# Zeroing the rows of absent blocks in h: a shift gated per group of blocks, with three scaling instructions per k-tile

## The diff under test

A small tensor `seen_shift` holds, for each k-tile, the shift times the flag of the first block of each of three groups of blocks: 0-1, 2-3 and 4-7. The scaling activation of a tile is cut into one instruction per group, each with its own bias; the scale stays. The flags of blocks 0, 2 and 4 are 1 up to the core's own number, so on cores 4 to 7 all three are 1; on cores 2 and 3 the last is 0, and on cores 0 and 1 the last two are 0.

```diff
+SEEN = [(0, 2), (2, 4), (4, 8)]
...
+        seen_first = valid_sb[:, 0:2 * len(SEEN):2]
...
+        seen_shift = sb("seen_shift", [P, KD, len(SEEN)])
...
-                sa.activation(h_f32[:, k % 2, a:b], pair(3)[:, a:b], ACT.Identity, bias=mods[:, SHIFT1, k:k + 1],
-                              scale=mods[:, SCALE1, k:k + 1]).then_inc(h_scaled, 1)
+                for g, (first, last) in enumerate(SEEN):
+                    if a <= first * P < b:
+                        cols = slice(first * P, last * P)
+                        ins = sa.activation(h_f32[:, k % 2, cols], pair(3)[:, cols], ACT.Identity,
+                                            bias=seen_shift[:, k, g:g + 1], scale=mods[:, SCALE1, k:k + 1])
+                ins.then_inc(h_scaled, 1)
...
             def shift_tile(k):
-                ada_sum(ada_items.index((SHIFT1, k)), mods).then_inc(shift_made, 1)
+                link(ada_sum(ada_items.index((SHIFT1, k)), mods))
+                ve.tensor_scalar(seen_shift[:, k, :], seen_first, mods[:, SHIFT1, k:k + 1], None, ALU.mult).then_inc(shift_made, 1)
```

## The computation

```python
SEQ, D_MODEL, HEADS, D_FF = 1024, 1024, 8, 2816
def reference(x, c, ...):                       # one layer, float32
    cond = silu(c)
    sh1, sc1, g1, sh2, sc2, g2 = split(cond @ ada_w + ada_b, 6)
    h = rmsnorm(x, pre_mix_g) * (1.0 + sc1) + sh1
    q, f, i, g = split(h @ w_in, 4)
    q = silu(q); f = lb + (1 - lb) * sigmoid(f); k = 1 - f; v = i
    # per head, over all earlier tokens: S_t = f_t * S_(t-1) + k_t v_t ; o_t = q_t S_t
    o = rmsnorm(recurrence(q, f, k, v), gnorm_g) * silu(g)
    x = x + g1 * rmsnorm(o @ w_out, post_mix_g)
    h = rmsnorm(x, pre_ffn_g) * (1.0 + sc2) + sh2
    a, b = split(causal_dwconv(h @ w_up), 2)    # width 3
    return x + g2 * rmsnorm((silu(a) * b) @ w_down, post_ffn_g)
```

## Baseline

| what | value |
|---|---|
| median of 3 runs | 450.83 us (450.37 to 451.69) |
| the profiled execution, its own time | 450.25 us |
| its span, slowest core (core 1) | 448.5 us |
| spans of cores 0 to 7 | 448.0, 448.5, 446.5, 447.7, 431.7, 427.3, 445.7, 447.5 us |
| mean granted TensorE clock, cores 0 to 7 | 0.929, 0.920, 0.930, 0.930, 0.985, 0.989, 0.934, 0.937 |
| busy: PE, DVE, ACT, POOL | 416.4, 267.2, 150.4, 42.6 us |

### One profiled run, no edit

One profiled execution on the slowest core, in us unless ns is written; L12 is line 12 of the kernel. 1 busy time (PEld: TensorE's weight loads), 2 busy tenths in 40 slices (PEclk: granted clock), 3 DMA queues, 4 the chain that ended last, 5 costly groups with the idle time before them and its releaser, 6 DMA issues.

```text
span 448.5 us, 7077 instructions; the slowest of 8 cores (427.3 to 448.5 us)
## 1 busy us (share of the span) xinstructions
PE 416.4 (93%) x2838; PEld 386.3 (86%) x2838; DVE 267.2 (60%) x522; ACT 150.4 (34%) x254; POOL 42.6 (9%) x98
## 2 busy tenths in 40 slices
PE   0279999999999999999999999999889999999994
PEld 0158788999889998999999999999689999999993
DVE  1577767894199344642873623352547777777775
ACT  3664753333123220113101012210364443444343
POOL 6261222021002100000000000000000000000000
PEclk9988999999999999988888888888878899999998
DMA  8999747339227824596133110899944999999601
GB/s 230 322 324 297 255 136 232 105 88 252 89 60 232 242 85 142 161 289 211 49 96 95 50 49 0 246 315 341 342 143 116 313 342 328 316 312 322 229 1 47
DMA packets 26848, 87.48 MB, mean 195 GB/s; under 512 B 2752, under 2 KB 5952, under 8 KB 26816
## 3 DMA queue, kind: packets, MB, share of 16 engines
q1 hardware_dynamic: 22208, 70.00, 49.1%
q0 software_dynamic: 4608, 17.04, 12.5%
HBM read 86.50 MB, written 0.52 MB: 194 GB/s over the span
## 4 chain that ended last, share of the span: by engine, by line
PE 45%; issue 42%; DVE 5%; DMA 4%; SPq 2%; ACT 1%; POOL 0%; DVEq 0%; POOLq 0%; ACTq 0%
PE ps L1211 18%; PE ps L1175 16%; DMA x_sb<-x 4%; PE ps L1252 3%; DVE ada_first L786 3%; PE ps L1227 2%; PE ps L1155 2%; PE ps L1272 1%; DVE hT L820 1%; SPq L369 1%; PE ps L1270 1%; DVE w_split L811 0%; PE ps L1232 0%; PE ps L1276 0%; ACT w_split L511 0%
## 5 line engine op out<-in xcount | busy, mean ns | idle before, releaser
L1211 PE MATMUL ps<-w_split,hT 128*128 128x256 f32 x768 | 104.9, 297 | 0.0
L1211 PEld LDWEIGHTS ps<-w_split,hT 128*128 128x128 f32 x768 | 99.5, 206 | 0.6
L1175 PE MATMUL ps<-hT,w_split 128*128 128x512 f32 x384 | 94.0, 404 | 4.8 <-DVE hT L820 4.8
L1175 PEld LDWEIGHTS ps<-hT,w_split 128*128 128x128 f32 x384 | 73.7, 194 | 20.9 <-DVE hT L820 5.7
L1417 PEld LDWEIGHTS ps<-h,ffn_w 128*128 128x128 f32 x704 | 86.6, 200 | 3.2 <-issue 1.5
L1417 PE MATMUL ps<-h,ffn_w 128*128 128x130 f32 x704 | 87.1, 285 | 1.3 <-ACT h L704 1.3
L786 DVE SCALAR_TENSOR_TENSOR ada_raw<-ada_raw,cond 128x1040 f32<-128x1040 f32 x32 | 38.9, 1237 | 9.5 <-DMA ada_raw<-ada 9.5
L588 ACT ACTIVATE v_ring<-ps,vec 128x256 f32<-128x256 f32 x24 | 11.4, 475 | 78.5 <-PE ps L1211 78.5
L1427 PE MATMUL ps<-wd_split,act_split 128*128 128x512 f32 x132 | 35.2, 407 | 0.0
L719 ACT ACTIVATE conv<-ps,vec 128x128 f32<-128x128 f32 x44 | 20.2, 458 | 44.6 <-PE ps L1417 44.5
L488 POOL DMA_DIRECT2D ada_raw<-ada x32 | 18.0, 563 | 172.1 <-DVE ada_raw L786 172.1
(11 more groups left out here) (153 smaller groups left out, 446.5 us busy)
## 6 DMA issues: line engine op xcount, KB each, us to landing
ffn_w<-w_up SPq DMA_DIRECT2D x44, 512.0 KB, 7.2
ada_raw<-ada POOLq DMA_DIRECT2D x32, 520.0 KB, 5.5
ffn_w<-w_down SPq DMA_DIRECT2D x22, 512.0 KB, 8.7
ada_first<-ada SPq DMA_DIRECT2D x16, 520.0 KB, 10.6
x_sb<-x SPq DMA_DIRECT2D x8, 512.0 KB, 12.6
raw<-w_i SPq DMA_DIRECT2D x8, 512.0 KB, 5.3
raw<-w_q SPq DMA_DIRECT2D x8, 512.0 KB, 5.1
raw<-w_g SPq DMA_DIRECT2D x8, 512.0 KB, 6.5
```

Source lines behind the costliest of these rows:

```text
L1175: last = pe.matmul(ps[:, 2 * F_BANKS[h] + half, :], w_split[:, s, a, k * P:(k + 1) * P], hT[:, b, k, half * BANK:(half + 1) * BANK], start ...
L1211: last = pe.matmul(ps[:, bank, 0:2 * P], hT[:, a, k, tile * P:(tile + 1) * P], w_split[:, s, b, at_k:at_k + 2 * P], start=(k == 0 and m == ...
```

## Measured

New time over old: 1.0043, so close to no change.

The changed kernel takes 453.23 us (median of 15 runs) against 451.57 us for the kernel before, measured beside it; the ratio is 1.0043, with a 95% interval of 1.0033 to 1.0054, or about +1.9 us (1.5 to 2.4). In some executions of either kernel (up to 490 us) the cores of one die ran at a lower clock; every ratio here is taken over the undisturbed ones alone, so it is not exactly that of the two medians. The forecast was 452.6 us from a base of 450.83, that is +1.75 us.

What follows compares the result with a forecast made beforehand. PE, busy nine tenths or more after the start stage, was taken as the bound, so delays there move everything. 0.56 + 0.2 + 0.69 + 0.3 = about 1.75 us took 450.8 to 452.6 us, range 446.5 to 454.3.

Steps and rivals of the forecast that it cites:

- Where it acts: Start stage, where tiles of x are made for PE: a delay moves everything behind it, no later stage gives it back.
- The price of the split: ACT, per tile: three scaling activations instead of one, 0.345 us fixed and 0.84 ns a column, cost 0.69 us more.
- Slack between tiles: Steady part of the start stage: about 0.3 us of slack swallows part of each added 0.69 us.
- Behind the table load: Start stage, where PE waited 1.07 us for DVE behind ACT's table load: the whole 0.69 us is exposed.
- The beginning: First two tiles, where DVE is the chain: each exposes 0.28 us for its linked multiply, 0.56 us together.
- The clock: Die 0: zero rows lighten matmuls; clock staying 1.00 from 192 us could give about 435 us; chance of over 0.3% faster 0.17.

Runs made afterwards that it cites:

- all flags one: Changed kernel with the shift multiplied by ones instead of the flags, so rows of absent blocks keep the shift; ratio 1.0043 against the kernel before.

## Review

### Why the prediction was right, and which of its terms were off

**The main cause.** The change costs 1.9 us because it lengthens two chains of the start stage, where PE still waits for its tiles. The three scaling activations take 1.69 us per tile instead of 1.21; alone they made the kernel slower by a ratio of 1.0028 (1.0016 to 1.0040). The multiply on DVE alone gave 1.0018 (1.0008 to 1.0028). That is about 1.3 and 0.8 us, and together, within these intervals, the measured 1.0043 (1.0033 to 1.0054).

**Where it acts: right.** The forecast put the cost in the start stage, where tiles are made for PE, and had nothing behind it give it back. On core 2 the last tile of that stage leaves its mark at PE's first transpose of keys, 75.81 us before and 78.76 after, 2.95 us later (0.8 us of this is only that x was normalised later in that run, the fourth block at 17.95 us and not at 17.12); the projections of q began 2.95 us later too (183.40 and 186.35 us). PE is busy without a gap in between (107.00 of the 107 us from 76 to 183, in both), so nothing could be made up.

**The price of the split: mis-sized.** It was put at 0.69 us, from two single activations (0.345 us fixed each). Back to back they overlap, and three cost 0.48 us more than one, two 0.24.

**Slack between tiles: right in kind.** The forecast had about 0.3 us of slack in each tile swallow part of the added time. The chain for a tile is turn (PE transposes x), scale, high half (both ACT), low half (DVE). Core 2 before:

```profile
35.83 4.38 PE L1175 MATMUL ps<-hT,w_split 128*128 128x512 f32 x18
...
41.11 1.21 ACT L522 ACTIVATE h_f<-ps,mods 128x1024 f32<-128x1024 f32 x1 [2.29 <-PE ps L1155]
...
44.34 1.22 DVE L820 TENSOR_TENSOR hT<-h_f,hT 128x1024 fp32r<-128x1024 f32 x1
...
45.80 4.36 PE L1175 MATMUL ps<-hT,w_split 128*128 128x512 f32 x18
```

Scaling began at 41.11 us, 5.28 us after the start two tiles back (35.83), and the low half was done at 45.56; PE started at 45.80. So the chain allows a start 9.78 us after the one two tiles back (5.28 + 4.45 + 0.05 of hand-over, read from core 2 after, where PE started at 42.91 on a low half done at 42.86), while PE's own work needs 9.97: 0.19 us of slack in this loop of two tiles, where the forecast read 0.3 from the gap between one low half and its start. With 0.48 us more the chain is 10.26, and measured were 5.27 + 5.01 in turns; with 0.24 us more (a kernel with two groups, so two activations per tile) it is 10.02, measured 5.02 + 5.01. Hence about 0.27, 0.04, 0 and 0.28 us more in the four distances between starts that have no table load in them, 0.6 us in all, where the forecast had 0.5.

**Behind the table load: right place, 0.48 instead of 0.69.** The forecast had the whole added time of ACT show in the one tile that is made while ACT loads a table. ACT loads it for 1.28 us there, DVE and then PE wait for what ACT does behind it, and the distance between starts went from 6.31 to 6.79 us.

**The beginning: a term too small.** The forecast had 0.56 us for two multiplies in the DVE chain, 0.28 us each. Measured were 0.95 us for the multiplies and the split together: 0.45 after the last block of x was normalised, and 0.50 before the fifth one, which was overlooked. That second part has a cause of its own. The first half tile is scaled ahead of the squares of blocks 4 to 7 on ACT, so its multiply (0.26 us, measured with the multiply alone) and its second activation (0.24 us, measured with the split alone) delay these squares and all that follows from them. This 0.39 us too little and the 0.21 us too much behind the table load partly cancel, so it is in part luck that +1.75 came so close to +1.9.

**The clock: rightly set aside.** The strongest way to a faster kernel was that zero rows lighten die 0 and keep its clock up. It did not happen: on core 2 the granted clock fell to 0.81 at 193 us before and 194 us after, 10 and 8 us after its q projections began, which read the own block alone, and it came back 160 us later in both. The mean granted clocks of cores 0 to 3 were 0.929, 0.920, 0.930 and 0.930 before and 0.931, 0.922, 0.921 and 0.924 after. With the instructions kept and no row made zero the ratio was the same 1.0043 (1.0027 to 1.0059). The Trainium skill, in "TensorE: Matmul & The Clock Gate" under "Seeing it yourself", tells of a limit at 13/16 of the clock that all-zero operands do not trip. The level agrees (0.81); the zero rows here fill only part of the operands of some cores, and did not move it.

### What to carry to other kernels

An extra instruction costs only what the slack of its chain does not hold, and that slack is found from the distance between starts against the length of the chain, two tiles back where two are in flight. Here 0.24 us per tile was nearly free and 0.48 was not, while the tile behind a table load had no slack at all. Price back-to-back pieces from a run of several, not from single ones, and look for what is queued on the same engine behind the very first piece. Zeros that removed no instruction removed no time that these runs can see.

### What was not expected of the hardware

The three-element multiply on DVE took 0.23 us in some tiles and 0.37 in others, on core 2 of the changed kernel:

```profile
50.42 0.37 DVE L806 TENSOR_SCALAR seen_shift<-vec,mods 128x3 f32<-128x3 f32 x1
50.48 0.29 POOL L481 COPY h_own<-h_f 128x128 f32<-128x128 f32 x1
...
57.33 0.23 DVE L806 TENSOR_SCALAR seen_shift<-vec,mods 128x3 f32<-128x3 f32 x1
```

It is 0.37 where POOL's copy of 128 columns begins 0.06 us behind it, and both end within 0.02 us of each other (50.79 and 50.77); with no copy beside it, it is 0.23. One multiply of this core met the last 0.11 us of a longer copy (34.47 to 35.82 us) and still took 0.23. "SBUF — State Buffer" of the Trainium skill, under "SBUF: two separate sides", describes a pair of ports that VectorE (for some of its instructions) and GpSimd share as a lock: whichever starts first holds it for its whole instruction, and the other waits. The common end would fit a multiply that waits for the copy; against it, by the record the multiply began 0.06 us first, though POOL was then still busy with two one-column copies (49.95 to 50.54 us). No run took the copies away, so the cause is not shown.

The second one: near the first projections the granted clock on record does not tell how fast PE works. Windows of PE on core 2 of the changed kernel:

```profile
28.00:31.00 3.00, 0.94 (x5) 0.77 1.00 321
...
33.00:35.00 2.00, 1.84 (x4) 0.50 1.00 345
...
37.00:39.00 2.00, 2.00 (x15) 1.00 0.90 292
```

PE had been idle for two thirds of 28 to 31 us. It was granted 0.50 (1.2 GHz) from 31 to 35 us, and 1.00 again from 37 us. The same core before the change showed 1.00 throughout, yet its nine matmuls there were slow as well:

```profile
31.55 3.65 PE L1175 MATMUL ps<-hT,w_split 128*128 128x512 f32 x9 [0.32 <-DVE hT L820]
```

They took 3.65 us, and 3.85 in the changed kernel, where later tiles need 4.38 us for eighteen. So here a recorded 1.00 is no sign of full speed. Between the end of the second tile's low half and the start of its projections the cores lose 0.05 to 1.2 us: 0.07 us where the eight transposes ahead of that start took 1.03 us (core 2 before), and 1.19 where they took 1.91 (core 0 after), with 1.00 on record for both cores from 33 to 39 us. The medians of this stretch are 0.41 us in both kernels, so it does not touch their comparison. In the executions with the split alone, the multiply alone and all flags one they are 0.20, 0.82 and 0.91 us; whether that comes from the kernel or from the execution no run shows.
